# Banded attention: the mask moved from a matmul onto the scores to a minimum on the probabilities

## The diff under test

The second matmul of each unit, identity times mask, is left out. The exponential is taken of the unmasked scores, and VectorE then takes the minimum of PT and a table, in place; the table holds 3e38 where a key is kept and 0 where it is not. The matmuls of the values and the ones read PT after that. The table has the size of the mask before. The mask of the dense attention is as it was.

```diff
 NEG = -30000.0
+BIG = 3.0e38
...
                 def qk(U, g=g, ks=ks, jq=jq, qcols=qcols):
                     a = nxt("A", 4)
                     mi = 0 if ks == jq + 1 else 1
-                    mm_group([(psA[a][:], KsT[:, g, ks * 128:(ks + 1) * 128], QsT[:, :, qcols], True, False),
-                              (psA[a][:], ident_bf[:], msw_bf[:, mi, :], False, True)],
-                             [tok("KsT"), tok("QsT"), tok("ident"), tok("msw")], [tA[a]])
+                    mm_group([(psA[a][:], KsT[:, g, ks * 128:(ks + 1) * 128], QsT[:, :, qcols], True, True)],
+                             [tok("KsT"), tok("QsT")], [tA[a]])
                     p = nxt("PT", 4)
                     act(PT[p][:], psA[a][:], AF.Exp, [tA[a]], [tok(f"PT{p}")], scale=SC_SWA)
+                    vop("dve", lambda e: e.tensor_tensor(PT[p][:], PT[p][:], msw_bf[:, mi, :], ALU.min),
+                        [tok(f"PT{p}"), tok("msw")], [tok(f"PT{p}")])
                     U["p"] = p
...
-    maskp = np.where(k > q, 0.0, NEG).astype(np.float32)
...
-    msw = np.concatenate([np.tile(maskc, (1, 4)), np.tile(maskp, (1, 4))], axis=1).astype(np.float32)
+    keepc = np.where(k <= q, BIG, 0.0).astype(np.float32)
+    keepp = np.where(k > q, BIG, 0.0).astype(np.float32)
+    msw = np.concatenate([np.tile(keepc, (1, 4)), np.tile(keepp, (1, 4))], axis=1).astype(np.float32)
```

## The computation

```python
def sliding_window_sink_attention(q, k, v, sinks):
    # q (B,S,8,64), k,v (B,S,2,64); blocks of 128 queries, keys of this and the previous block
    s = jnp.einsum('bnqhgd,bnkhd->bnhgqk', qb, kk).astype(jnp.float32) * scale
    rel = qi + SWA_BLOCK - ki                            # query pos - key pos
    band = (rel >= 0) & (rel < SWA_WINDOW)               # (BLK, 2BLK)
    valid = band[None] & has_prev                        # (nb, BLK, 2BLK)
    s = jnp.where(valid[None, :, None, None], s, NEG_INF)
    sink = jnp.broadcast_to(
        sinks.astype(jnp.float32).reshape(1, 1, HKV, G, 1, 1), s.shape[:-1] + (1,))
    p = jax.nn.softmax(jnp.concatenate([s, sink], axis=-1), axis=-1)[..., :-1]
    out = jnp.einsum('bnhgqk,bnkhd->bnqhgd', p.astype(v.dtype), vv)
```

## Where the time went without the edit

| | |
|---|---|
| time, median of 2 runs | 507.75 us (507.33 to 508.17) |
| span of the profiled execution | 509.3 us (cores: 502.9 to 509.3) |
| TensorE busy (matmul) | 427.9 us, 84% |
| ScalarE busy | 293.9 us, 58% |
| VectorE busy | 219.3 us, 43% |
| GpSimd busy | 107.2 us, 21% |
| granted TensorE clock, mean of a core | 0.988 to 0.995 of full speed |

### One profiled run, no edit

How to read it: one execution, slowest core, us unless ns; L and a number is a source line. 1 busy time by engine, 2 the same in 40 slices (tenths; PEclk the granted TensorE clock), 3 DMA queues, 4 the chain that set the end, 5 groups by cost and what they waited for, 6 DMA issues and landing times.

```text
span 509.3 us, 7549 instructions; the slowest of 8 cores (502.9 to 509.3 us)
## 1 busy us (share of the span) xinstructions
PE 427.9 (84%) x2201; PEld 201.5 (40%) x2244; DVE 219.3 (43%) x332; ACT 293.9 (58%) x557; POOL 107.2 (21%) x104
## 2 busy tenths in 40 slices
PE   0158989677989896889899888999989996999994
PEld 0123344243434442444344433555434442444441
DVE  1454744554556436422655447310556436100026
ACT  1446548467335675685245874887325584677734
POOL 3000262514330024022510033020340015000000
PEclk9999999899999999999999998999999999999998
DMA  7997446025005000340024000440004400000004
GB/s 183 312 330 226 189 59 107 2 90 200 0 35 214 2 0 1 127 163 1 1 82 167 0 3 0 127 164 0 2 0 175 157 1 0 2 0 2 0 1 165
DMA packets 12999, 41.91 MB, mean 82 GB/s; under 512 B 1952, under 2 KB 1952, under 8 KB 12960
## 3 DMA queue, kind: packets, MB, share of 16 engines
q1 hardware_dynamic: 11808, 39.33, 22.9%
q0 software_dynamic: 1152, 2.10, 2.8%
HBM read 35.13 MB, written 8.39 MB: 85 GB/s over the span
## 4 chain that ended last, share of the span: by engine, by line
PE 68%; ACT 10%; DVE 8%; issue 7%; DMA 4%; POOL 2%; DVEq 0%; ACTq 0%; SPq 0%; POOLq 0%
PE psA L258 51%; PE psL L258 8%; PE psO L258 8%; ACT rr L248 2%; DMA xst<-x 2%; DVE xs_bf L478 2%; POOL QrT L414 2%; DMA wst<-cst 1%; ACT PT L248 1%; PE psA L494 1%; DVE t_1 L409 1%; ACT tstat L248 1%; ACT hT L248 1%; ACT Vm L248 1%; ACT th L248 1%
## 5 line engine op out<-in xcount | busy, mean ns | idle before, releaser
L248 ACT ACTIVATE PT<-psA 128x512 bf16<-128x512 f32 (+1 forms) x222 | 113.3, 549 | 24.1 <-PE psA L258 22.2
L258 PE MATMUL psA<-hT,w_in_bf 128*128 128x512 bf16 x532 | 123.3, 385 | 4.2 <-ACT hT L248 1.3
L258 PEld LDWEIGHTS psA<-hT,w_in_bf 128*128 128x128 bf16 x544 | 53.4, 99 | 69.5 <-issue 8.6
L258 PE MATMUL psA<-w_out_bf,gate 128*128 128x512 bf16 x252 | 56.3, 379 | 4.8 <-DVE t_1 L409 4.2
L258 PE MATMUL psO<-PT,Vm 128*128 128x512 bf16 (+3 forms) x155 | 53.5, 346 | 3.7 <-ACT PT L248 3.5
L258 PE MATMUL psA<-QnT,KnT 128*128 128x512 bf16 (+3 forms) x156 | 54.0, 346 | 1.9 <-ACT PT L248 1.7
L258 PE MATMUL psL<-PT,ones_bf 128*128 128x512 bf16 (+3 forms) x158 | 54.3, 347 | 0.3
L258 PE MATMUL psA<-QrT,KrT 128*128 128x512 bf16 (+3 forms) x156 | 53.9, 346 | 0.2
L697 DVE SCALAR_TENSOR_TENSOR rr<-psO,rr 128x512 f32<-128x512 f32 x16 | 11.1, 692 | 97.0 <-ACT rr L248 85.3
L699 POOL TENSOR_TENSOR gate<-rr,gate 128x512 bf16<-128x512 f32 x16 | 21.9, 1366 | 144.2 <-DVE rr L697 144.2
L625 POOL TENSOR_TENSOR gate<-rr,gate 128x512 bf16<-128x512 f32 x16 | 18.5, 1156 | 141.2 <-DVE rr L622 141.2
(11 more groups left out here) (98 smaller groups left out, 605.4 us busy)
## 6 DMA issues: line engine op xcount, KB each, us to landing
xst<-x SPq DMA_DIRECT2D x24, 512.0 KB, 4.6
wst<-x SPq DMA_DIRECT2D x8, 512.0 KB, 5.5
out<-xst SPq DMA_DIRECT2D x8, 512.0 KB, 3.1
out<-wst SPq DMA_DIRECT2D x8, 512.0 KB, 2.6
Vm<-w_in SPq DMA_DIRECT2D x6, 560.0 KB, 15.0
KnT<-w_in SPq DMA_DIRECT2D x6, 560.0 KB, 10.7
wst<-w_in SPq DMA_DIRECT2D x4, 560.0 KB, 13.2
w_out_bf<-w_out POOLq DMA_DIRECT2D x8, 256.0 KB, 9.7
```

What stands on the lines that cost most here:

```text
L248: return e.activation(out_ap, in_ap, func, **kw)
L258: ins = e.matmul(o, l, r, start=st, stop=sp_)
```

## On the chip

Change in run time: +5.9%.

The changed kernel takes 537.7 us (536.8 to 538.7), 1.0588 of the time before (95% interval 1.0543 to 1.0632): 30 us slower, where 13 us were forecast. The forecast of the direction was right, the time lies outside the range.

A forecast was written before the change was run, and what follows sets the result against it. It took ScalarE's wait for exponential, minimum and addition in turn to bound each banded attention stage: 3.9 us of waits, bubbles and normalising products netted to some 3.2 us, four stages +13 us, 521 us; 8 in 10 between 514 and 529.

The forecast's parts named there:

- the waits for the addition together with the late first minimum: In each banded attention stage, ScalarE's waits and the delayed first minimum, less bubbles saved: some 3.2 us, +13 us in four.
- the logarithm must wait for exponential, minimum and addition in turn: At a group's end in banded attention, ScalarE waits about 1.3 us, three times a stage, 3.9 us.
- taking the matmul away gives little: Banded attention: 62 x 0.215 = 13 us of TensorE go, but ScalarE keeps its 3.45 us a group.
- the minimum takes near 0.42 us: VectorE's minimum in banded attention, bf16 throughout, was expected near 0.42 us, as half as many elements take.
- The bound of 0.69 us: Slow minimum on VectorE: at 0.69 us VectorE itself bounds the stage, some 6 us a stage, up to 531 us.
- three waits of ScalarE for TensorE early in the stage, 0.8 us, go: TensorE bubbles ahead of three early exponentials of a banded attention stage, 0.8 us, were to vanish.
- the normalising products (1.9 us on VectorE ahead of the first minimum) delay it, and half comes back: Start of a stage: three products, 1.9 us on VectorE, delay the first minimum; about half of the 0.8 us comes back.
- the strongest way out: ScalarE catches up in the next stage's slack, TensorE 3.4 us a stage shorter: about 508 us; within 2% given 0.25.

## Review

### Why the prediction was right in direction and too low in size

**Direction: right.** The forecast was that an operation queued on VectorE would cost more than a matmul taken from TensorE gives. With the matmul taken out alone the kernel takes 508.4 us, 0.9996 of the kernel before; with the minimum added it takes 537.7 us.

**The main cause of the 30 us is that minima stand in VectorE's queue ahead of the addition for which ScalarE, and behind it TensorE, wait**; half clock and a hold-up beside GpSimd come on top. In the changed kernel the addition of the second group started 4 us after its operand was ready, behind a product and four minima that VectorE did without a pause. The four stages of banded attention take 104.0 us where they took 76.0, and the rest of the kernel moves by little. Of the 28 us:

| part | us in four stages | from |
|---|---|---|
| ScalarE's logarithm waits for minima and addition, and the fill of the stage (up to its first logarithm) waits for the first minimum | 16.3 | with idle matmuls in TensorE's waits, which held the clock at full speed, the fill was longer than before by 2.2 us in the first block and by 1.8 us in the other three; with GpSimd's product with the gate left out, the next two groups were 2.18 us longer than before, four times |
| half clock on TensorE while a stage fills | 6.7 | those idle matmuls: 104.0 to 97.3 us in the stages, 537.7 to 530.9 us in the time |
| one minimum per group held up beside GpSimd's product | 5.0 | groups 4.52 us apart without that product, 5.14 us with it; two a stage, four stages; the time went to 533.0 us |

The first row is put together from two runs; no run had the clock held and GpSimd's product out with the order left as it was.

**The steps that failed.** The forecast had no term for the hold-up beside GpSimd (5.0 us) nor for the clock (6.7 us): both were put at nothing without a reason. And the term that it had, the waits for the addition together with the late first minimum, it put at 3.2 us a stage, 13 us; it measured 4.1 us a stage, the 16.3 us of the first row. Step by step:

**Step: the logarithm must wait for exponential, minimum and addition in turn, 1.3 us, three times a stage. Mechanism and place right, size right only where GpSimd was silent.** ScalarE waited 1.22, 1.84 and 1.85 us. Without GpSimd's product all three were 1.22 to 1.23 us. What the step left out is that behind the product VectorE then has four minima with no pause: once one of them takes 1.36 us, VectorE's own row (0.6 product, 2.3 minima, 0.6 addition, 1.6 wait for ScalarE: 5.1 us) sets the group, not ScalarE's. Putting the addition ahead of one of the four minima brought the kernel to 528.8 us. With clock and GpSimd out of the way that same edit is worth 0.65 us in the fill (10.28 to 9.63) and 0.49 us in each of two groups (4.52 to 4.03), 6.5 us in four stages; the 9 us that the time gave lie in part in fills at another clock and outside the stages.

**Step: taking the matmul away gives little, since ScalarE keeps its 3.45 us a group. Right in the time, not quite in the way.** With the matmul gone and no minimum the groups were 3.17 us apart instead of 3.43, and where the clock stayed at full speed a stage was 1.3 us shorter. In half of the fills after the first block the clock fell, and the slowest core kept nothing.

**Step: the minimum takes near 0.42 us. Right for one alone** (median 418 ns), wrong for the mean (538 ns). The Trainium skill, VectorE: DVE Perf Modes, "The perf-mode tier table", has the two-input operation in bf16 in SBUF at twice the rate of float32. The trace agrees in direction, 0.42 us against the 0.69 us of the two-input operations with float32 operands, a ratio of 1.6 for 512 elements. The bound of 0.69 us that the prediction gave for a slow minimum was not what made the kernel slow.

**Left out: the minimum meets GpSimd.** Before the change, VectorE's operations in this stage next to GpSimd's product all read one operand from PSUM, and none was long (0.69 us throughout). The minimum reads two operands from SBUF, and the second of each run lasts from just after the start of GpSimd's product until 0.3 us after its end. The Trainium skill, SBUF — State Buffer, "SBUF: two separate sides", says that a VectorE operation with two SBUF inputs and a GpSimd operation that reads SBUF want the same pair of ports, and that the one that comes second is blocked until the first is through. The trace agrees for the minimum that comes second: it alone stretches (1.36 us), and with the product gone no minimum is over 0.43 us. The other order is hardly seen: in one group GpSimd's product started 0.19 us before the end of a minimum, and took 1.20 us where its mean is 1.165 us (1.156 before).

**Left out: the clock.** The sum was made at 0.215 us a matmul throughout. TensorE was without work for 2.48 us ahead of its first product and came back at 1.2 GHz, 0.43 us a matmul. While the stage fills the exponentials wait for TensorE, so this counts: 1.5 us in the last stage. In the groups that follow the clock is down again, at no cost. The Trainium skill, TensorE: Matmul & The Clock Gate, "What's actually happening", says that activity is what gives the array its full clock; the run with ten idle matmuls in the wait agrees, 1.00 where it was 0.86, and 530.9 us.

**Step: three waits of ScalarE for TensorE early in the stage, 0.8 us, go. Wrong.** They grew to 1.60, 0.68 and 0.30 us, and with the clock held one wait of 0.98 us, for the first minima, was still there.

**Step: the normalising products (1.9 us on VectorE ahead of the first minimum) delay it, and half comes back. Right, but its sum was not kept.** Put elsewhere (in a kernel that also had the addition ahead of one minimum, the clock held and GpSimd's product out), the products gave 0.8 us a stage. But the terms as written, 3.9 less 0.8 plus half of 1.9, give 4.05 us a stage, 16 us and about 524 us in all, and not 3.2 us and 521. That 4.05 lies so near the measured 4.1 is partly luck, since the 0.8 us did not go.

**Step: the strongest way out, waits hidden in the next stage. It did not happen.** From the third logarithm to the first copy it is 4.10 us before and after, and the stretches between the stages differ by at most 1.4 us on the profiled cores.

With the addition ahead of one minimum, the hold-up and the clock all dealt with the kernel still took 520.3 us, and with the normalising products moved 518.9 us, 1.0203 of the kernel before. What of that is left in the stages is 0.6 us in each of two groups, where three minima stand between product and addition, and about 1 us (0.4 us with the products moved) in the fill. In the profiled executions the four stages then sum to 82.9 us against 76.0, and the spans are 518.2 and 509.3 us: about 2 us lie outside the stages. They are in the stretch after the first stage, 83.9 us against 81.4 (on seven of the eight cores 82.9 to 83.9, before 80.9 to 81.5), and what they come from stays open.

### What to carry to other kernels

In this kernel, moving work from a matmul to VectorE was priced by what stood behind it in VectorE's queue, and not by its duration alone. For a like change, find the operation for which another engine waits next, and ask whether the new one comes ahead of it. Then look at what GpSimd runs at that moment if the new operation reads two operands from SBUF. And when a matmul is taken out of a stage that TensorE fills with pauses, look at the pauses and at the granted clock after them, on every core: here half of the fills after the first block fell to a lower clock, and the saving was gone on the slowest core.

### What was not expected of the hardware

- A VectorE minimum on bf16 in SBUF of 0.42 us took 1.36 us beside a GpSimd product of 1.15 to 1.20 us, while GpSimd's product stayed within 0.05 us of its usual time. Additions and products with one operand in PSUM were 0.68 to 0.69 us in every run.
- TensorE came back at half clock after 2.48 us without work, and in the run with the mask matmul only taken out after a wait of 1.15 us that followed two of 0.99 and 0.20 us; before the change, with a wait of 0.93 us in the same place and a second matmul behind each score, it kept its full clock in 23 of 24 fills of the last three blocks over the eight cores. In the one other it came back at half clock after the same wait of 0.93 us, so the wait alone does not decide it.
